# Half of a projection's units moved from the first gather stage to the second

## What was changed

Stage 0 keeps units 0 to 14 of the second part; units 15 to 28 move into stage 1, spread over its first 55 gathers or so, ahead of the mixer of tile 2. They accumulate in two banks of the mixer's own PSUM tile, where units 20 to 28 had one bank between them. Stage 1 has marks of its own: its first segment holds 50 U and 24 V gathers, and 60 V of its own tile (44 before) are taken at its end. The third part's 29 units are spread over the stages 2 and 3 in place of 1, 2 and 3. The final norm's row is loaded without the wait for the stores of the second part that stood ahead of it, since that wait now stands in the same stage already.

```diff
@@ -94,7 +94,8 @@
 LATE = (PARTS - 1) * UNITS
 LATE_TURNED = [len([n for n in range(u) if by_token(n % UNITS)]) for u in range(LATE + 1)]
 LATE_CONVS = [len([n for n in range(u) if n % UNITS < CONVS]) for u in range(LATE + 1)]
-UNITS_OF = {0: (0, UNITS)} | {1 + n: (UNITS + UNITS * n // 3, UNITS + UNITS * (n + 1) // 3) for n in range(3)}
+EARLY = 15
+UNITS_OF = {0: (0, EARLY), 1: (EARLY, UNITS), 2: (UNITS, UNITS + UNITS // 2), 3: (UNITS + UNITS // 2, 2 * UNITS)}
 
 LEVELS = [1 << n for n in range(7)]
 NEG = -1e4
@@ -154,9 +155,12 @@
 
 SEGMENTS = 61
 TURN_SEGMENT = 39
-AHEAD = [56] + [44] * (TILES - 2) + [0]
+AHEAD = [56, 60] + [44] * (TILES - 3) + [0]
 U_MARKS = ((0, 0), (1, PRELUDE), (24, 80), (30, 96), (TURN_SEGMENT, PICKS))
 V_SHARES = ((0, 0), (1, 0), (28, 9), (31, 10), (TURN_SEGMENT, 10))
+LONG_PRELUDE = 76
+LATER_U = ((0, 0), (1, 50), (24, 98), (30, 108), (TURN_SEGMENT, PICKS))
+LATER_V = ((0, 0), (1, 4), (28, 9), (31, 10), (TURN_SEGMENT, 10))
 EVEN_U = ((0, 0), (TURN_SEGMENT, PICKS))
 EVEN_V = ((0, 0), (1, 0), (TURN_SEGMENT, 10))
 FOLDS = [("W", n, 0) for n in range(4 * LISTS)]
@@ -171,23 +175,18 @@
 
 
 PIECES = 4
-EARLY = CONVS
 
 
 def with_units(seq, ends, e):
 
     first, to = UNITS_OF[e]
     total = len([item for item in seq if item[0] in "UV"])
-    if e == 0:
-        groups = [(first, EARLY, 1, PICKS - 12, 5, 8), (EARLY, to, PICKS + 4, total - 4, 5, 4)]
-    else:
-        groups = [(first, to, 16, total - 16, 8, 13)]
+    begin, end, taps, turn = (1, PICKS - 12, 5, 8) if e == 0 else (1, LONG_PRELUDE - 21, 5, 8) if e == 1 else (16, total - 16, 8, 13)
     points = []
-    for first, to, begin, end, taps, turn in groups:
-        for n in range(first, to):
-            at = begin + (end - begin) * (n - first) // (to - first)
-            points += [(at + j, n, (f"B{j}",)) for j in range(PIECES)]
-            points += [(at + PIECES - 1, n, "Q"), (at + taps, n, "KZ"), (at + turn, n, "DY")]
+    for n in range(first, to):
+        at = begin + (end - begin) * (n - first) // (to - first)
+        points += [(at + j, n, (f"B{j}",)) for j in range(PIECES)]
+        points += [(at + PIECES - 1, n, "Q"), (at + taps, n, "KZ"), (at + turn, n, "DY")]
     points.sort(key=lambda p: p[0])
     new, new_ends, gathers, j = [], [], 0, 0
     for k, item in enumerate(seq):
@@ -223,7 +222,7 @@
     begun = AHEAD[e - 1] if 0 < e <= TILES else 0
     ahead = AHEAD[e] if e < TILES else 0
     before = P - TAIL - begun
-    u_marks, v_shares = (EVEN_U, EVEN_V) if e in (0, TILES - 1, TILES) else (U_MARKS, V_SHARES)
+    u_marks, v_shares = (EVEN_U, EVEN_V) if e in (0, TILES - 1, TILES) else (LATER_U, LATER_V) if e == 1 else (U_MARKS, V_SHARES)
     v_marks = tuple((at, begun + before * part // 20 * 2) for at, part in v_shares)
     v = begun
     for u_end, v_end in zip(share_ends(u_marks), share_ends(v_marks, 2)):
@@ -771,7 +770,7 @@
             return SMALL if n % UNITS == SMALL_UNIT else P
 
         def unit_bank(n):
-            return y_ps[:, n % 2] if n < EARLY else b_bank[:]
+            return y_ps[:, n % 2] if n < EARLY else bank[:, n % 2] if n < UNITS else b_bank[:]
 
         def unit_sums(n):
 
@@ -840,10 +839,12 @@
         @block.sync
         def _(sp):
             def body(m, e):
+                if m is not None and e is not None:
+                    sp.wait_ge(s["picks_turned"], m)
+                    sp.wait_ge(s["gates_ready"], m)
+                if e == 1:
+                    run_units(e)
                 if m is not None:
-                    if e is not None:
-                        sp.wait_ge(s["picks_turned"], m)
-                        sp.wait_ge(s["gates_ready"], m)
                     if m >= FIRST_TILES and (m - FIRST_TILES) % PART_TILES == 0:
                         all_stored((1 + (m - FIRST_TILES) // PART_TILES) * UNITS)
                     if m == 1:
@@ -866,9 +867,12 @@
                         sp.wait_ge(s["wq_ready"], 4 * (l - FOLD_SLOTS + 1))
                         sp.dma_start(ring[:, l % FOLD_SLOTS], A["w_q_T"][l]).then_inc(wq_loaded[l % FOLD_SLOTS], 16)
                 if e == 1:
-                    all_stored(UNITS)
                     with nc.allow_non_contiguous_dma(reason="a row for all partitions"):
                         sp.dma_start(final_row[:], A["norm_final_w"].rearrange("(o d) -> o d", o=1).broadcast_to([P, D])).then_inc(s["final_loaded"], 16)
+                else:
+                    run_units(e)
+
+            def run_units(e):
                 for n in range(*UNITS_OF.get(e, (0, 0))):
                     if n < UNITS - 2 or n >= UNITS - 1:
                         load_unit(n + 2 if n < UNITS - 2 else n + 1)
@@ -958,7 +962,6 @@
                             pe.wait_ge(s["hn_weighed"], PART_TILES)
                         if n >= UNITS:
                             pe.wait_ge(s["hn_loaded"], 16)
-                        if n >= EARLY:
                             pe.wait_ge(s["b_silu"], n)
                             pe.wait_ge(s["b_framed"], LATE_TURNED[n])
                         elif n >= 2:
```

## The computation

```python
h = rmsnorm(x, norm_mix_w)
proj = h @ w_in                      # 3,600 columns
# group A: convolution over 4 frames, SiLU, chunked state-space scan, gate, norm
# group B: the same convolution, chunked gated delta rule, norm, gate
x = x + concat(y_ssd, y_gdn) @ w_out
hf = rmsnorm(x, norm_ffn_w)
scores = (hf @ w_q) . sub_keys       # 8 heads, 2 x 128 keys each
idx, gates = top 16 of the sums of the two top-16 lists, per head; softmax
act = gelu(einsum('td,tkd->tk', hf, u_tab[idx]))
x = x + einsum('tk,tkd->td', gates * act, v_tab[idx])
out = rmsnorm(x, norm_final_w)
```

## The kernel as it stood

| what | value |
|---|---|
| time, median of 3 runs | 3466.55 us (3445.63 to 3470.4) |
| profiled execution: its time | 3465.45 us |
| profiled execution: its span | 3463.3 us |
| busy TensorE matmul / VectorE / GpSimd | 73% / 59% / 57% |
| granted TensorE clock, mean | 0.873 |
| gather queue (q0) | 1078.14 MB, 81.8% of 16 engines' span |
| first gather / first V matmul / first stage's picks ready | 293 us / 617 us / 293 us |

### Its profile

How to read it: one execution, slowest core, us unless ns; L and a number is a source line. 1 busy time by engine, 2 the same in 40 slices (tenths; PEclk the granted TensorE clock), 3 DMA queues, 4 the chain that set the end, 5 groups by cost and what they waited for, 6 DMA issues and landing times.

```text
span 3463.3 us, 27456 instructions
## 1 busy us (share of the span) xinstructions
PE 2533.4 (73%) x9080; PEld 1051.0 (30%) x9080; DVE 2037.3 (59%) x4748; ACT 540.6 (16%) x1185; POOL 1966.1 (57%) x2094
## 2 busy tenths in 40 slices
PE   8994878757885788767885677667775768655587
PEld 7862554224321333224231232123211312101111
DVE  4437778376576656665476656766666656655300
ACT  3433542111120121211120000000010001000000
POOL 1002335565666666665666666666666666666665
PEclk9997989879998999988998888888897888866799
DMA  7405879999999999998999999999999999999998
GB/s 250 153 25 203 286 240 337 347 391 338 383 357 391 380 361 394 353 388 316 390 357 386 382 356 373 373 396 360 369 367 398 347 378 359 373 364 377 347 370 325
DMA packets 355213, 1181.05 MB, mean 341 GB/s; under 512 B 41968, under 2 KB 72304, under 8 KB 354816
## 3 DMA queue, kind: packets, MB, share of 16 engines
q0 software_dynamic: 296368, 1078.14, 81.8%
q1 hardware_dynamic: 57552, 96.97, 8.0%
q10 hardware_dynamic: 1152, 4.19, 0.3%
HBM read 1157.20 MB, written 21.42 MB: 340 GB/s over the span
## 4 chain that ended last, share of the span: by engine, by line
POOL 24%; PE 24%; issue 16%; another core or an unknown queue 14%; DMA 10%; DVE 6%; ACT 2%; SPq 0%; POOLq 0%; ACTq 0%; DVEq 0%
POOL ring L931 24%; PE y_psum L1013 6%; DMA ring<-in_peer_v_dram,picks_T 6%; PE tile_psum L1166 4%; PE b_bank L967 4%; DMA ring<-in_peer_u_dram,picks 3%; PE y_psum L967 2%; PE tile_psum L1145 2%; DVE ring L1398 2%; PE tile_psum L1109 1%; PE tile_psum L1108 1%; PE tile_psum L1090 1%; DVE final_row L1391 1%; DMA arena<-zgs_scr 1%
## 5 line engine op out<-in xcount | busy, mean ns | idle before, releaser
L1398 DVE CUSTOM_DVE_ANT_0 ring<-ring,h_psum 128x1024 f32<-128x1024 f32 x1024 | 1233.0, 1218 | 720.3 <-DMA ring<-in_peer_u_dram,picks 586.5
L1013 PE MATMUL y_psum<-ring,spread 128*32 128x512 f32 x4096 | 1327.9, 675 | 432.5 <-DMA ring<-in_peer_v_dram,picks_T 340.5
L931 POOL DMA_INDIRECT ring<-in_peer_u_dram,picks x1024 | 968.9, 946 | 766.9 <-issue 269.6
L931 POOL DMA_INDIRECT ring<-in_peer_v_dram,picks_T x1024 | 973.1, 950 | 607.5 <-issue 283.4
L1013 PEld LDWEIGHTS y_psum<-ring,spread 128*32 128x32 f32 x4096 | 263.8, 117 | 1385.9 <-DMA ring<-in_peer_v_dram,picks_T 695.0
L1166 PE MATMUL tile_psum<-w_q,arena 128*128 128x512 f32 x512 | 236.5, 617 | 32.4 <-issue 16.3
L967 PE MATMUL b_bank<-ring 128*128 128x384 f32 (+1 forms) x544 | 198.6, 507 | 14.0 <-issue 14.0
L1166 PEld LDWEIGHTS tile_psum<-w_q,arena 128*128 128x128 f32 x512 | 100.1, 198 | 160.0 <-issue 138.7
L1256 ACT COPY spread<-zero 128x8 f32<-128x8 f32 (+1 forms) x104 | 21.5, 207 | 772.9 <-remote 498.9
L967 PEld LDWEIGHTS b_bank<-ring 128*128 128x128 f32 (+1 forms) x544 | 99.7, 191 | 110.5 <-issue 62.1
L1145 PE MATMUL tile_psum<-w_out,arena 128*128 128x512 f32 x256 | 120.2, 613 | 8.5 <-issue 8.4
(11 more groups left out here) (245 smaller groups left out, 2341.4 us busy)
## 6 DMA issues: line engine op xcount, KB each, us to landing
ring<-in_w_units_dram SPq DMA_DIRECT2D x42, 512.0 KB
ring<-in_peer_u_dram,picks POOLq DMA_INDIRECT x1024
ring<-in_peer_v_dram,picks_T POOLq DMA_INDIRECT x1024
arena<-in_w_units_dram SPq DMA_DIRECT2D x28, 512.0 KB, 3.9
ring<-in_w_q_T_dram SPq DMA_DIRECT2D x16, 512.0 KB, 4.2
res<-in_w_units_dram SPq DMA_DIRECT2D x14, 512.0 KB
arena<-tok_scr SPq DMA_DIRECT2D x7, 768.0 KB
w_q<-in_x_dram SPq DMA_DIRECT2D x8, 512.0 KB, 9.5
```

Of the source, the lines that this page charges most:

```text
L931: pool.indirect_dma_start(ring[:, j], None, tables[kind], bass.IndirectOffsetOnAxis(ap=at, axis=0)).then_inc(filled[j], 16)
L1013: last = nc.tensor.matmul(y_ps[quad * STEPS:(quad + 1) * STEPS, half], lines[:, quad, at:at + STEPS], ring[:, j, half * BANK:(half + 1) * ...
L1398: nc.vector.tensor_tensor_reduce(out=ring[:, j], in0=ring[:, j], in1=h_ps[:], scale=1.0, scalar=0.0, op0=ALU.mult, op1=ALU.add, accum_out= ...
```

## Expected

The prediction took the kernel to be bound by moving rows into the ring from the first gather on. It summed 35 - 15 - 5 to a gain of some 15 to 25 us and forecast 3,442 us, range 3,390 to 3,482.

## On the chip

Slower: a run takes 2.5% more time than it did.

The changed kernel takes 3547.85 us (median of 10 runs, 3538.68 to 3557.15) where the kernel before takes 3462.55 us (10 runs): a ratio of 1.0251, with a 95% interval of 1.0228 to 1.0275. It is 85 us slower. The profiled execution has a span of 3535.0 us, 71.7 us more than that of before.

The account below looks back on a forecast made before the run.

Parts of the forecast that it names:

- It adds fourteen units to the head of stage 1 ... I estimate 15.: Head of stage 1: the fourteen added units run two banks deep with no mixer competing, so they cost 15 us.
- its price from stage 0: Head of stage 1: at stage 0's 2.9 us each, the fourteen added units would cost 40 us.
- About 35 us come back: Stage 0: removing units 15 to 28 returns 2.9 us for each of five and 2.3 for each of nine.
- The loss against the steady rate: Stage 0, 293 to 617 us: 282 GB/s against 371 loses 78 us, 57 before 470 us and 21 after.
- I allow 5 us: Third part over two stages: added PE and ACT work where DMA is nearly full loses 5 us.
- The way to the other side: Tile 2's mixer starts late, needs 324 us; stage 2's gathers wait 68 us for picks, kernel about 3,535 us.

## Review

### Why the prediction was wrong

The forecast was 3,442 us, a gain of some 25 us; it became a loss of 85. Its own sum, 35 back in stage 0 less 15 and 5, gives 15 us, which is about 3,452 us; the other ten had no working.

**Main cause.** Fourteen units were taken out of a place where they cost 15 us and put at the head of a stage where they cost some 65 to 80. With that move alone, the third part spread over three stages, the kernel was 66 us slower than before (ratio 1.0198, 1.0157 to 1.0240), with stage 0's 15 us of gain in it. Two things make that place dear.

The first is the order. Stage 1 must run all these units before the mixer of tile 2, since that mixer reads their results and stands behind them in the order of TensorE and ScalarE. Before, the mixer began 34 us into the stage and had the rest of its 378 us to run beside the gathers; after, it begins 186 us in, and the stage lasts 454 us. With 27 units there in place of 14 it lasted 530. In those 186 us only 82 gathers are issued, 127 us of work at the 1.55 us each of before; the other 178 go at 1.51 us.

The second is the DMA engines. In stage 0 of the kernel before they were busy to 0.83, in stage 1 to 0.96. The changed kernel's stage 1 in two stretches, to about the end of the units and from there on:

```profile
678.00:824.00 146.00, 112.34 (x358) 52.25 (x354) 58.18 (x98) 50.94 (x72) 59.85 (x65) 0.91 0.80 287
824.00:1132.00 308.00, 229.43 (x826) 85.17 (x826) 188.64 (x479) 28.93 (x70) 186.34 (x197) 0.88 0.95 355
```

That makes 151 MB; with the third part's split alone, and so with no unit in stage 1, the stage moved 132 MB (363 us at 364 GB/s). Sixteen more gathers are 8 of the 19 MB between them. The other 11, mostly the units' weights and results, are by estimate 29 us at the steady 371 GB/s, already twice what the forecast put down. The rest of the loss is time in which the DMA engines stand idle: their share was 0.97 without units and is 0.90 with them.

**"It adds fourteen units to the head of stage 1 ... I estimate 15."** This is the step that failed. The estimate took "no mixer competes with them there" for a saving. But the gathers compete with them there, and the mixer is then still to come. Measured were 5.8 us for each unit, by the two kernels with 14 and 27 units (stage 1 of 454 and 530 us), which makes 81 us for 14. The move alone gives the same, 66 us and the 15 of stage 0; stage 1 without units (363 us, 91 less) gives 66, when 25 are taken off for the 16 gathers. The forecast had 15, and 40 by its price from stage 0.

**"About 35 us come back" in stage 0.** 15 came. The loss against the steady rate had been shared out evenly over the units that ran during it. Counting gathers shows that the first 96 took 255 us with all units and 252 without the fourteen, and that some 12 us came beside the end of tile 1's mixer and after it. Yet with two units in place of 15, stage 0 was 68 us shorter. So the units' cost there isn't linear: the last fourteen were nearly free, the first ones weren't. Why 15 and 20 units keep the same pace is not settled; ScalarE waited 68.0 us for projections in the changed kernel's stage 0, so TensorE came to them late, but no run took that apart.

**"I allow 5 us" for the third part over two stages.** It was 23 us, measured alone (ratio 1.0060, 1.0031 to 1.0088). Nine units fewer gave stage 1 only 15 us; four or five more cost stages 2 and 3 28 and 16, as the DMA share there fell from 0.98 and 0.96 to 0.94.

**The way to the other side.** The forecast's strongest way to a slower kernel was the late mixer of tile 2, priced at about 3,535 us, and its time nearly came, by luck in the main. It had the mixer start after 74 of 252 gathers (82 of 260 it was) and need 324 us from there; it took 230 to the first half of its picks. And it expected the loss as a wait of stage 2's gathers for their picks. GpSimd waited for picks just once in the whole run, at the very start. The gathers of stage 1 themselves slowed instead, held by slots: 88.8 us of waiting for the V matmuls, which free them, where there had been 39.2.

From 720 to 840 us the changed kernel issues only 50 gathers, 2.4 us each. How this hole in stage 1 comes about can be read in its trace. Instructions of TensorE (start, length, line, count, idle before and what ended it; L970 is a unit's projection, L1016 the V):

```profile
742.59 0.49 PE L979 MATMUL b_bank<-ident,final_row 128*128 128x128 f32 x3
749.11 5.28 PE L970 MATMUL tile_psum<-ring 128*128 128x384 f32 x8 [6.03 <-DMA ring<-in_w_units_dram]
754.32 1.91 PE L1016 MATMUL y_psum<-ring,spread 128*32 128x512 f32 x8
...
770.68 2.93 PE L970 MATMUL tile_psum<-ring 128*128 128x384 f32 x4 [6.18 <-DMA ring<-in_w_units_dram]
773.53 2.38 PE L1016 MATMUL y_psum<-ring,spread 128*32 128x512 f32 x8
...
776.23 4.04 PE L970 MATMUL tile_psum<-ring 128*128 128x384 f32 x12
```

The same places as stretches:

```profile
743.00:749.00 6.00, 0.08 (x1) 0.00 (x0) 3.27 (x6) 2.06 (x3) 0.00 (x0) 0.85 0.93 373
749.00:755.00 6.00, 5.89 (x12) 2.78 (x14) 0.00 (x0) 2.76 (x3) 0.00 (x0) 0.58 0.42 120
764.00:770.00 6.00, 0.49 (x2) 0.00 (x0) 2.60 (x6) 1.19 (x1) 0.00 (x0) 0.81 0.96 367
770.00:774.00 4.00, 3.32 (x6) 1.36 (x8) 0.00 (x0) 1.87 (x3) 0.00 (x0) 0.50 0.01 4
```

TensorE stands idle while the DMA engines bring a unit's weights along with the gathers already issued (0.93 and 0.96 busy). When the weights are there the eight slots are full, the V that would free them wait behind the unit's matmuls, and now the DMA engines stand idle (0.42 and 0.01). The two take turns. That weights and gathers share the engines is what the Trainium skill says ("DMA: Bandwidth & Descriptors", Issuing engines are not separate DMA queues): transfers run on the same 16 engines whichever engine starts them. The trace agrees: the load issued at 738.8 us let TensorE go on 10.3 us later, while such a load ahead of the gathers lands in 4.0 us.

But this hole is only the form the loss takes here. With only U gathers among the units it went, and another opened at the mixer's start, where the gathers stood still for 54 us; the time did not change (ratio 1.0237). With most weight loads cut to an eighth, some 21 us came back (1.0190), 13 of which are by estimate the bytes left out (5 MB at 371 GB/s). With tile 1's data given to the mixer of tile 2, so that it had none to wait for, about 13 us came back (1.0214, 1.0193 to 1.0235, not clear of the changed kernel's 1.0228 to 1.0275), and none with U alone among the units (1.0241). With 120 U ahead of the mixer the gathers lost nothing beside the units and all of it beside the mixer (1.0243).

So each order of the gathers moves the loss, and none removes it. The more gathers go beside the units, the slower the units are: from the first projection to the end of the last they took 135 us with 61 gathers issued, 154 with 82 and 198 with 128. And what the gathers gain there they lose beside the mixer. That one stage cannot hold these units, then the mixer, and 260 gathers (403 us at the pace before) in much less time than this is argued from these runs and not shown: no run separates the share of the order from that of the bytes. Nor is it shown why a unit takes some 10 us at the head of stage 1; the loads of its weights explain about 1 of them (135 us against 125 for all fourteen).

### What to carry to other kernels

Work that another chain depends on is not made cheaper by moving it to where that chain does not compete with it: ask first when its reader can then start, and whether the shared resource, here the DMA engines, has room left in that place. The share of a loss that falls on each of twenty work items in a stretch is no price for taking some of them out; here the last fourteen were worth 1.1 us each and the thirteen before them 5.2. And a hole in the traffic that goes when one wait is taken away is the cause only if the time goes with it.

### What the hardware showed beside that

TensorE's clock fell in these short holes too. After 6.18 us idle, four matmuls of a unit took 2.93 us, with a granted clock of 0.50 from 770 to 774 us, the lower of its two levels (1.2 GHz); four of the same form took 1.45 to 1.56 us where TensorE had been busy. The eight V matmuls behind them took 2.38 us in place of 1.91. After the wait of 6.03 us, eight matmuls of a unit took 5.28 us, and 2.85 where TensorE had been busy. So each of these two waits for weights cost some 2 us more afterwards. With the gathers running undisturbed beside the units the DMA engines moved 411 GB/s for 40 us, well over the 371 of the steady stretch.
